# Passages between blocks: low parts two tiles behind, one burst of square sums, and a third early weight piece

### What does this kernel compute?

```python
def rmsnorm(x, g):
    return x * lax.rsqrt(jnp.mean(x * x, axis=-1, keepdims=True) + EPS) * g

def ffn_half(x, pre_g, w_up, w_down, post_g):
    h = rmsnorm(x, pre_g)
    gate, up = jnp.split(h @ w_up, 2, axis=-1)
    y = (jax.nn.silu(gate) * up) @ w_down
    return x + 0.5 * rmsnorm(y, post_g)

def layer(x, l):
    x = ffn_half(x, ...)                   # pre_a, post_a
    u = rmsnorm(x, P['mix_pre_gain'][l])   # mix: three attention branches from u @ w_in
    ...
    y = merged @ P['w_o'][l]
    x = x + rmsnorm(y, P['mix_post_gain'][l])
    return ffn_half(x, ...)                # pre_b, post_b
```

### Which lines change?

- The third weight piece of a passage gets a buffer of its own (`piece_t`), and ScalarE makes its high part right behind the first two, ahead of the passage, and no longer between the first half's root and the first tile.
- VectorE makes the low part of tile k-2, not k-1, between scaling and adding tile k.
- For `post_a` and `post_b`, ScalarE evacuates the second half's last tile behind tile 2 (was 3), makes its root behind tile 3 (was 4), and VectorE inverts it behind tile 4 (was 5).
- TensorE sums the squares of all four token quarters in one burst behind the last tile, not one half behind tile 1 of the second half and the other at the end. The first output tile's low products of the second half go into the loop, two tiles behind, and the spread goes ahead of the third output tile's low products.
- In the output projection, the wait for a tile's place stands before its own products.

```diff
@@ -86,6 +86,7 @@
 N_NORM, N_SQ = 8, 53
 LAG = 5
 LAG_A = 3
+LAG_B = 2
 QUARTER = TOK // 4
 SPREAD = {n: i for i, n in enumerate(("pre_a", "post_a", "mix", "mix_post", "pre_b", "post_b"))}
 
@@ -93,7 +94,7 @@
 FIRST_HALF = {"post_a": (0, 1), "mix_post": (1, 2), "post_b": (3, 1)}
 N_FIRST = 4
 NEXT = {"post_a": "mix", "mix_post": "pre_b", "post_b": "pre_a"}
-AT = {"post_a": dict(act=(3, 4), dve=5, pe=(0, 4)), "mix_post": dict(act=(1, 2), dve=4, pe=(1, 4)), "post_b": dict(act=(3, 4), dve=5, pe=(0, 4))}
+AT = {"post_a": dict(act=(2, 3), dve=4, pe=(0, 4)), "mix_post": dict(act=(1, 2), dve=4, pe=(1, 4)), "post_b": dict(act=(2, 3), dve=4, pe=(0, 4))}
 
 
 STEPS = [(p, s) for p in range(4) for s in range(NBLK)] + [(4, 4)]
@@ -203,6 +204,7 @@
         u_l = region_r("u_l", 2 * KF * TOK, KD, TOK)
         piece_h = region_r("piece_h", (ARENA - 2 * PIECE) // 8 * 8, 2, PIECE)
         piece_f = region_r("piece_f", 30336, 2, 1024)
+        piece_t = region_r("piece_t", 29024, 1, 1024)
         piece_b = nc.alloc_sbuf_tensor_at("piece_b", [P, 256], BF16, offset=arena_at + 4 * (ARENA - 512))
         gate_s = sq
 
@@ -456,7 +458,7 @@
 
             def ffn(l, p0, c0):
                 for j in range(8):
-                    low(l, p0, j, (c0 + j // 2, j % 2), (j % 2) * 1024, 1024, piece_f if j < 2 else piece_h)
+                    low(l, p0, j, (c0 + j // 2, j % 2), (j % 2) * 1024, 1024, piece_f if j < 2 else piece_t if j == 2 else piece_h)
                 with pool.Fori(0, 4) as i:
                     for j in range(8):
                         low(l, p0, i * 8 + 8 + j, (c0 + j // 2, j % 2), (j % 2) * 1024, 1024, piece_h)
@@ -474,7 +476,7 @@
                 def lows(a, b):
                     for i in range(a, b):
                         ch, at, n = IN_PIECES[i]
-                        low(l, PC_M, i, (CH_M + ch, i % 2), at, n, piece_f if i in (0, 1, 4, 5) else piece_h if i == 2 else piece_m)
+                        low(l, PC_M, i, (CH_M + ch, i % 2), at, n, piece_f if i in (0, 1, 4, 5) else piece_t if i == 2 else piece_m)
 
                 lows(0, 4)
 
@@ -684,20 +686,17 @@
                     pe.wait_ge(S["sq_ready"], l * N_SQ + q0 + K)
                 quarters(sq[:, (K - 1) % 2, :], False).then_inc(S["half_sum" if b == 0 else "sq_used"], 1)
 
-            def sum_squares(l, post, b):
+            def sum_squares(l, post):
 
                 pre, after = NEXT[post], l + (post == "post_b")
-                if b == 0:
-                    pe.wait_ge(S["half_squares"], (passage(l, post) + 1) * KD)
-                    pe.wait_ge(S["half_xnew"], (passage(l, post) + 1) * KD)
-                else:
-                    pe.wait_ge(S["sq_ready"], after * N_SQ + NORMS[pre][1] + KD)
+                pe.wait_ge(S["half_squares"], (passage(l, post) + 1) * KD)
+                pe.wait_ge(S["half_xnew"], (passage(l, post) + 1) * KD)
+                pe.wait_ge(S["sq_ready"], after * N_SQ + NORMS[pre][1] + KD)
                 for k in range(KD):
-                    for q in (2 * b, 2 * b + 1):
+                    for q in range(4):
                         ins = mm(PS[32 * q:32 * q + 32, 6, HALF:HALF + QUARTER], ones[:, 0:32],
                                  squares(pre)[:, k, QUARTER * q:QUARTER * q + QUARTER], start=k == 0, stop=k == KD - 1, skip_group_check=True)
-                if b == 1:
-                    ins.then_inc(S["sq_used"], KD)
+                ins.then_inc(S["sq_used"], KD)
 
             def square_sum(l, norm, k):
 
@@ -816,14 +815,15 @@
                     pe.wait_ge(S[ready_l[0]], ready_l[1] + k + 1)
                     for g in range(3):
                         product_of(g, 1, high[g], x_l, k, False, False)
-                    if k == 1:
-                        sum_squares(l, post, 0)
-                sum_squares(l, post, 1)
+                    if k >= LAG_B:
+                        product_of(0, 1, low[0], x_h, k - LAG_B, False, False)
+                sum_squares(l, post)
                 for g in range(3):
-                    for k in range(KD):
+                    if g == 2:
+                        spread(l2, NEXT[post])
+                    for k in range(KD - LAG_B if g == 0 else 0, KD):
                         ins = product_of(g, 1, low[g], x_h, k, False, k == KD - 1)
                     ins.then_inc(done[g % 2], 1)
-                spread(l2, NEXT[post])
 
             def first_pair(l, piece, w_l, x_h, x_l, ready, buf, units=(0, 1)):
 
@@ -858,7 +858,7 @@
                         split_product(l, g, l * PC_LAYER + p0 + f * 2 + g, g, ring_r[:, ch % NSLOT, g * 1024:g * 1024 + 1024],
                                       u_h, u_lo, buf=piece_h)
 
-                w_h = (piece_f[:, 0, :], piece_f[:, 1, :], piece_h[:, 0, :])
+                w_h = (piece_f[:, 0, :], piece_f[:, 1, :], piece_t[:, 0, :])
                 w_l = (ring_r[:, c0 % NSLOT, 0:1024], ring_r[:, c0 % NSLOT, 1024:2048], ring_r[:, (c0 + 1) % NSLOT, 0:1024])
                 if (l, h0) == (0, 0):
                     for g in range(2):
@@ -941,7 +941,7 @@
                                   x_h, x_l)
 
                 r_h, r_l = [raw_h[:, k, :] for k in range(KD)], [raw_l[:, k, :] for k in range(KD)]
-                opening(l, "post_a", l, T_M, l * PC_LAYER + PC_M, (piece_f[:, 0, :], piece_f[:, 1, :], piece_h[:, 0, :]),
+                opening(l, "post_a", l, T_M, l * PC_LAYER + PC_M, (piece_f[:, 0, :], piece_f[:, 1, :], piece_t[:, 0, :]),
                         (ring_r[:, ch % NSLOT, 0:1024], ring_r[:, ch % NSLOT, 1024:2048], ring_r[:, (ch + 1) % NSLOT, 0:1024]),
                         r_h, r_l, ("raw_high", l * KD), ("raw_low", l * KD))
                 split_tile("qI3", r_h, r_l, IN_PIECES[3][0], IN_PIECES[3][1])
@@ -1058,11 +1058,11 @@
                            m_h, m_l, ("merge_ready", l * KD), piece_m)
                 for n in range(2, KD - 2):
                     split_tile(f"wo{n}", m_h, m_l, *OUT_PIECES[n][:2])
-                for n in (KD - 2, KD - 1):
-                    open_tile(l, n % 2, turn_of(f"wo{n}"))
                 for b in range(2):
                     for n in (KD - 2, KD - 1):
                         u = n % 2
+                        if b == 0:
+                            open_tile(l, u, turn_of(f"wo{n}"))
                         piece = l * PC_LAYER + PC_M + PIECE_OF[f"wo{n}"]
                         w_l = ring_r[:, (ch + OUT_PIECES[n][0]) % NSLOT, OUT_PIECES[n][1]:OUT_PIECES[n][1] + 1024]
                         pe.wait_ge(S["w_high"], piece + 1)
@@ -1404,7 +1404,7 @@
                 A(dst[:, k, span], xT[:, k, span], ACT.Copy, scale=g_of(l2, NORMS[pre][1] + k)).then_inc(S["half_high" if b == 0 else full], 1)
                 A(squares(pre)[:, k, span], xT[:, k, span], ACT.Square).then_inc(S["half_squares" if b == 0 else "sq_ready"], 1)
 
-            def pass_on(l, norm, y, turn, scale, third):
+            def pass_on(l, norm, y, turn, scale):
 
 
                 m = FIRST_HALF[norm][1]
@@ -1413,8 +1413,6 @@
                 root_half(l, norm, 0)
                 if m == 2:
                     evac_half(l, norm, y, KD - 2, 1, turn, scale)
-                if third:
-                    third()
                 if (l, norm) == (DEPTH - 1, "post_b"):
                     evac_half(l, norm, y, KD - 1, 1, turn, scale)
                     root_half(l, norm, 1)
@@ -1441,7 +1439,7 @@
 
             def third_high(l, c0):
 
-                high(c0 + 1, 0, 0, 0, 1024, l, piece_h)
+                high(c0 + 1, 0, 0, 0, 1024, l, piece_t)
 
             def ffn(l, t0, c0, pre, post, v, following):
 
@@ -1502,16 +1500,8 @@
                     if n == KD - 1:
                         if following:
                             first_high(*following)
-
-                        def third():
-                            act.wait_ge(S["half_read"], q * KD + KD)
                             third_high(*following)
-
-                        def third_in():
-                            act.wait_ge(S["half_read"], q * KD + KD)
-                            high(CH_M + IN_PIECES[2][0], 0, 0, IN_PIECES[2][1], 1024, l, piece_h)
-
-                        pass_on(l, post, y_f, t0 + KF + 3, 1.0, (third if following[1] == CH_A else third_in) if following else None)
+                        pass_on(l, post, y_f, t0 + KF + 3, 1.0)
                         return
                     if n < KD - 1:
                         act.wait_ge(S["half_read"], q * KD + n + 1)
@@ -1668,7 +1658,8 @@
                     square(l, "mix_post", n, unit(u)[:, :, 0:HALF], scale=0.5)
                     to_queries(f"wo{n}", y_m[:, n, :], scale=0.5, at_hand=True)
                 first_high(l, CH_B)
-                pass_on(l, "mix_post", y_m, turn_of("wo7"), 0.5, lambda: third_high(l, CH_B))
+                third_high(l, CH_B)
+                pass_on(l, "mix_post", y_m, turn_of("wo7"), 0.5)
 
             def gate(l, m):
 
@@ -1908,12 +1899,13 @@
```

(5 more changed lines are left out.)

### What did one profiled run look like?

How to read it: one execution, slowest core, us unless ns; L and a number is a source line. 1 busy time by engine, 2 the same in 40 slices (tenths; PEclk the granted TensorE clock), 3 DMA queues, 4 the chain that set the end, 5 groups by cost and what they waited for, 6 DMA issues and landing times.

```text
span 3103.6 us, 54012 instructions
## 1 busy us (share of the span) xinstructions
PE 3007.7 (97%) x23006; PEld 2772.4 (89%) x23006; DVE 1510.7 (49%) x1818; ACT 1032.4 (33%) x1743; POOL 1065.1 (34%) x517
## 2 busy tenths in 40 slices
PE   9999999999999999999999999899999999999998
PEld 8999987956888989999999999879567889899998
DVE  4554252754355455553265541637543554555523
ACT  3222243363445242222232222432634442422221
POOL 3444333303232424334423343333032424244442
PEclk9999999999999999999999999999999999999999
DMA  4221253111111222222222212321021113122222
GB/s 154 95 81 70 93 134 108 69 37 69 51 65 53 95 84 96 83 84 75 99 81 82 94 65 85 120 101 64 29 70 51 65 62 126 57 96 81 82 76 75
DMA packets 46108, 252.67 MB, mean 81 GB/s; under 512 B 6224, under 2 KB 8368, under 8 KB 30064
## 3 DMA queue, kind: packets, MB, share of 16 engines
q1 hardware_dynamic: 40000, 232.63, 20.9%
q0 software_dynamic: 5840, 17.50, 2.2%
q10 hardware_dynamic: 96, 0.08, 0.0%
HBM read 234.33 MB, written 15.85 MB: 81 GB/s over the span
## 4 chain that ended last, share of the span: by engine, by line
PE 87%; DVE 5%; ACT 5%; issue 2%; DMA 0%; DVEq 0%; SPq 0%; ACTq 0%
PE PS L727 36%; PE PS L732 18%; PE PS L1130 13%; PE PS L625 2%; PE PS L737 2%; PE PS L1311 1%; PE PS L972 1%; PE PS L1099 1%; DVE xT L1900 1%; PE PS L910 1%; PE PS L1287 1%; PE PS L839 1%; DVE u_l L1861 1%; PE PS L1032 1%; ACT uT_r L1404 1%
## 5 line engine op out<-in xcount | busy, mean ns | idle before, releaser
L455 POOL TENSOR_TENSOR ring_r<-ring,piece_h 128x1024 fp32r<-128x1024 f32 (+1 forms) x234 | 615.5, 2630 | 1011.7 <-ACT piece_h L1434 1011.7
L1434 ACT ACTIVATE piece_h<-ring 128x1024 fp32r<-128x1024 f32 (+1 forms) x234 | 269.1, 1150 | 1124.2 <-PE PS L732 1108.5
L455 POOL TENSOR_TENSOR ring_r<-ring,piece_m 128x1024 fp32r<-128x1024 f32 (+1 forms) x156 | 331.4, 2130 | 795.7 <-ACT piece_m L1434 795.3
L727 PE MATMUL PS<-uT_r,piece_h 128*128 128x272 f32 x2624 | 542.6, 288 | 2.2 <-ACT rstd L1467 2.2
L727 PE MATMUL PS<-u_l,piece_h 128*128 128x272 f32 x2624 | 543.0, 288 | 0.0
L727 PEld LDWEIGHTS PS<-uT_r,piece_h 128*128 128x128 f32 x2624 | 410.8, 188 | 2.8 <-ACT rstd L1467 2.8
L732 PE MATMUL PS<-uT_r,ring_r 128*128 128x272 f32 x3040 | 412.0, 288 | 0.0
L727 PEld LDWEIGHTS PS<-u_l,piece_h 128*128 128x128 f32 x2624 | 411.1, 188 | 0.0
L732 PEld LDWEIGHTS PS<-uT_r,ring_r 128*128 128x128 f32 x3040 | 392.6, 188 | 0.0
L1872 DVE TENSOR_TENSOR rstd<-rstd,sq 128x544 f32<-128x544 f32 x34 | 106.4, 3129 | 346.2 <-ACT sq L1355 346.0
L727 PE MATMUL PS<-act_l,piece_h 128*128 128x272 f32 x1232 | 255.9, 290 | 0.0
(11 more groups left out here) (309 smaller groups left out, 4959.7 us busy)
## 6 DMA issues: line engine op xcount, KB each, us to landing
ring<-in_w_up SPq DMA_DIRECT2D x88, 1024.0 KB, 4.8
ring<-in_w_dn SPq DMA_DIRECT2D x64, 704.0 KB, 4.1
ring<-in_w_mg SPq DMA_DIRECT2D x48, 768.0 KB, 4.1
ring<-in_w_in SPq DMA_DIRECT2D x22, 1024.0 KB, 4.8
ring<-in_w_out SPq DMA_DIRECT2D x8, 1024.0 KB, 4.8
x_spill<-xT SPq DMA_DIRECT2D x2, 2176.0 KB, 17.8
xT<-x_spill SPq DMA_DIRECT2D x2, 2176.0 KB, 8.9
ring<-in_w_vb SPq DMA_DIRECT2D x8, 512.0 KB, 5.5
```

The lines of the kernel that those rows point to most:

```text
L455: nc.gpsimd.tensor_tensor(ring_r[:, ch[0] % NSLOT, at:at + n], w, hi, ALU.subtract).then_inc(S["w_low"], 1)
L727: mm(PS[:, 2 * u + b, 0:HALF], w, x[k][:, HALF * b:HALF * b + HALF], start=first and k == 0 and n == 0, stop=False)
L1434: A(buf[:, hs, 0:n], ring[:, ch % NSLOT, at:at + n], ACT.Copy).then_inc(S["w_high"], 1)
```

### How fast was the old version?

| what | value |
|---|---|
| median of 3 runs | 3104.35 us (3104.28 to 3105.32) |
| the profiled execution: its time, and its span in the profile | 3105.4 us, 3103.6 us |
| TensorE matmul busy | 3007.7 us, 97%, 23006 instructions |
| TensorE weight load busy | 2772.4 us, 89% |
| VectorE busy | 1510.7 us, 49% |
| ScalarE busy | 1032.4 us, 33% |
| GpSimd busy | 1065.1 us, 34% |
| chain that ended last, by engine | PE 87%, DVE 5%, ACT 5%, issue 2% |
| mean granted clock of TensorE | 0.991 |

### What was expected?

TensorE bounds most of the span, but a chain between VectorE and ScalarE bounds the five passages. Saving 4.6 + 1.06 + 1.05 = 6.7 us in each, 34 us, gives 3070 us, 3056 to 3087 in 8 of 10 cases.

### What happened to the run time?

The edit saved 1.2% of the run time.

The kernel after took 3066.44 us (median of 4 runs, 3065.21 to 3067.80) against 3104.84 us before: 38.4 us less, a ratio of 0.9875 with a 95% interval of 0.9858 to 0.9893. The forecast was 3070 us. The profiled execution took 3065.62 us.

The account below looks back on a forecast made before the run.

Parts of the forecast that it names:

- The shorter round: In the passages, low part two tiles behind: add-to-add falls from 1.51 to 1.18 us on about fourteen tiles, 4.6 us per passage.
- The third piece's copy leaves ScalarE's chain: In each passage, the copy ahead of the first tiles leaves the chain, which saves 1.06 us.
- The spread ahead of eight matmuls: At each passage's end, the spread moves ahead of eight matmuls, so the next block's factors start about 1.05 us earlier.
- One burst over four column groups takes the 2.05 us of half the sums: TensorE's square sums in the passages: 2 us per passage go, making room for the shorter chain, not added to it.
- The earlier evacuation takes away TensorE's wait of 3.21 us ahead of the second half's sum: In three passages, evacuating earlier should mostly remove TensorE's 3.21 us wait; makes room for the shorter chain, not added.
- the sum of 34 us: Predicted gain over all five passages: 4.6 + 1.06 + 1.05 = 6.7 us in each.

### Why was the prediction right, and where its terms were not?

The main cause of the 38.4 us is that VectorE no longer stands behind ScalarE in the passages. With the low part two tiles behind and nothing else, the kernel before took 3086.77 us, 17.9 us less; taking that one edit out of the kernel after cost 15.2 us. In the traces it gave 18.7 us by itself, where the whole change gave 34.2 us in the five passages. The round from one tile's add to the next went from 1.51 to 1.17 us, where the prediction, from a stretch without waits, said 1.18.

Term by term:

- **The shorter round, 4.6 us per passage.** Right in mechanism, a little large: alone it gave 4.0 us in the three passages behind a feed-forward block and 3.3 us in the two behind the output projection. With this edit alone TensorE waited in the first passage only 1.36 us ahead of the second half's sum and 2.35 us ahead of the next block, and for none of the tiles in between, so TensorE's own work has become the limit there.
- **The third piece's copy leaves ScalarE's chain, 1.06 us per passage.** As a place in ScalarE's list this was wrong. Put back between the root and the first tile, in its own buffer, the copy cost nothing in three passages and 0.8 us in two, and the timed run was the same (3066.42 us). In the kernel before the copy stood at 412.71 us because its buffer was in use until then; freed of that, it runs at 408.82 us in ScalarE's idle time. What the prediction left out is the subtraction that GpSimd makes behind the copy: beside it VectorE's first low part took 2.27 us before and 0.50 us after. What the own buffer is worth by itself was not tried and stays open.
- **The spread ahead of eight matmuls, 1.05 us.** The size is about right. TensorE's wait ahead of the next block's first product went from 2.35 to 1.16 us in the two passages to mix and from 0.72 us to nothing in the other three, so 1.2 and 0.7 us. The two passages to mix gave 1.5 us more behind that, which the prediction did not have: the block's first products ran at a granted clock of 0.57 behind the wait of 2.35 us and at 1.00 behind that of 1.16 us. The spread was not run apart, and neither was the move of six low products ahead of the sums.
- **One burst over four column groups takes the 2.05 us of half the sums.** Right to 0.03 us: 64 instructions in 2.08 us. That this only makes room for the shorter round and adds nothing was wrong. With the sums back in two bursts the passages lost 1.6 us each and the kernel took 3071.74 us: once the round is short, TensorE's work is on the path. The Trainium skill, in "TensorE: Matmul & The Clock Gate", section "Why this matters for your kernels", says that matmuls with fewer than 128 outputs (its small M) run at the same time when each puts its output into another column group. The trace agrees: with 32 outputs each, the time per instruction halved from two groups (32 in 2.05 us) to four (64 in 2.08 us).
- **The earlier evacuation takes away TensorE's wait of 3.21 us ahead of the second half's sum.** The wait did go, but the earlier place was not needed for it. With evacuation, root and inverse back at their old places it stayed away and the kernel took 3062.55 us, 3.9 us less than the change as a whole. There ScalarE is through with tile 3 before TensorE's last product ends, and the earlier place only makes ScalarE wait 1.79 us with tile 3 undone. This part of the change is a loss. The shorter round does not take the whole wait away either: with the low part two tiles behind and nothing else, 1.36 of the 3.21 us stayed. The rest went with the other edits. The copy's own buffer is the likely one, since in that run the first tile's high part stood behind the copy until 413.61 us and its low part took 2.26 us, but this is argued from the trace and was not run apart.
- **Left out of the sum: the wait in the output projection.** Moved alone it took the kernel before to 3097.87 us, 6.8 us less. The place of the second tile was waited for 2.22 us ahead of the first tile, and TensorE then ran from 1119 to 1123 us at a granted clock of 0.57.

So that the sum of 34 us met the passages' 34.2 us is in part luck, by terms that made up for each other. The round was counted at 4.6 us per passage and gave 3.7 by itself, the copy was counted at 1.06 us and its place gave little, the burst was not counted and gave 1.6 us, and the earlier evacuation cost 1.2 us in three passages. These figures come from different kernels and do not add up to the whole. The time came out 3.6 us below the forecast by the output projection's 7.9 us less the 2.3 us that were lost elsewhere, the largest loss being that TensorE, some 8.5 us earlier in layer 0, waits 9.7 us for weights where it waited 5.9 us.

### What carries over to other kernels?

Where two engines hand a tile back and forth, look at the order within each engine's list: an engine that asks for the answer in the same round stands for the other's whole latency. Asking one tile later took that wait away here and needed no new buffer. When such a round has been shortened, look again at the places that were tuned for the old one, since here an evacuation placed earlier for the sake of an old wait cost 3.9 us. Put a wait for a buffer directly ahead of the work that needs it, and read the granted clock behind an idle stretch of TensorE, since the stretch can cost more than its own length.

### What did the runs show of the hardware?

- TensorE's granted clock fell to its lower level (1.2 of 2.4 GHz) soon after an idle stretch of 2.22 us: 0.57 on average from 1119 to 1123 us, 12 matmuls in 2 us where 18 or 19 ran without the idle stretch. At each of the two places the idle time of 2.22 us so cost 3.96 us. Not every such stretch is followed by a fall: in the same trace TensorE stood 3.21 us ahead of 421.13 us and its clock stayed at 1.00 from 422 to 426 us, while the same wait in the kernel with the output projection's edit alone was followed by 0.54 and 0.61.
- VectorE's low part, which reads two tiles of SBUF, took 2.26 us instead of 0.50 when it began 0.44 us behind a GpSimd subtraction of 2.40 us, and ended 0.3 us behind it. With the copy put back in the passage, VectorE's add took 2.21 us instead of 0.44 beside the same subtraction. The Trainium skill, in "SBUF — State Buffer", section "Who interferes with whom", says that a VectorE instruction with two SBUF inputs contends with a GpSimd instruction that reads SBUF, and that the shared port pair is an exclusive lock. The trace agrees.
